# Key and value projections as seven products of quarters, on eight cores

## The diff under test

The keys of tiles 0, 1 and 2 and the values of tiles 1 and 2 are computed as seven products of 256x512 and 512x256 quarters (Strassen's form as Winograd ordered it). The other tiles keep their eight. GpSimd makes the four sums of token quarters for each of tiles 2, 1 and 0 and the four sums of weight quarters for keys and for values, in place in the loaded buffers. Products that are added on the way stay in a PSUM bank and accumulate (`STARTS`); three intermediate results per tile go to a float32 buffer `kept` by ScalarE, VectorE adds three others onto it, ScalarE makes the high part of the sum and GpSimd its low part. Loads are quarters (2 blocks x 4 chunks of 128) in place of blocks. The first four units run as two pairs by halves of the sum over the width: both units' first half, then both second halves. Queries come ahead of keys in the first part. 19 weights of the later units and of the output projection are split whole on GpSimd, in three operations each. Keys and values keep 2 tiles instead of 4, and what lay in their room has moved. The gating of the first half of the attention output is done on GpSimd. Units, splits and sums are placed by tables of ticks, 5 to a step.

```diff
+PRODUCTS = [(("x", 0, 0), ("w", 0, 0)), (("x", 0, 1), ("w", 1, 0)), (("S", 2), ("T", 2)), (("S", 1), ("T", 1)),
+            (("S", 3), ("T", 3)), (("S", 4), ("w", 1, 1)), (("x", 1, 1), ("T", 4))]
+NPROD = len(PRODUCTS)
+KEPT = {0: 0, 2: 1, 3: 2}
+ADDED = {1: 0, 4: 2, 5: 1}
+RESULT = {1: (0, 0), 4: (1, 1), 5: (0, 1), 6: (1, 0)}
+STARTS = (0, 1, 3)
-UNITS_PRE = [("v", 0, 3, 0), ("v", 1, 3, 0), ("v", 0, 3, 1), ("v", 1, 3, 1), ("k", 0, 3), ("k", 1, 3), ("k", 2, 3), ("k", 3, 3),
-             ("q", 0), ("q", 1), ("k", 0, 2)]
+UNITS_PRE = [("v", 0, TOP, 1), ("v", 1, TOP, 1), ("v", 0, TOP, 0), ("v", 1, TOP, 0), ("q", 0), ("q", 1),
+             ("k", 0, TOP), ("k", 1, TOP), ("k", 2, TOP), ("k", 3, TOP)] + grown("K", 2, range(3))
+PAIRED = (0, 2)
+SPLIT_BY_POOL = [('wo', 5), ('wo', 0), ('wo', 3), ('w1', 7, 2), ('w1', 2, 0), ('w1', 4, 1), ('w1', 1, 0), ('w1', 1, 1), ('wo', 4), ('w1', 0, 3), ('w1', 0, 1), ('w1', 4, 0), ('w1', 0, 0), ('wo', 7), ('w1', 3, 1), ('w1', 7, 0), ('wo', 6), ('w1', 2, 1), ('w1', 1, 3)]
...
         @block.tensor
+                _, t, number = unit
+                x_name, w_name = PRODUCTS[number]
+                tokens, columns_of = operands(operand(x_name, t)), operands(operand(w_name, G_K if kind == "K" else G_V))
+                first, second = (columns_of, tokens) if kind == "K" else (tokens, columns_of)
+                starts = number in STARTS
+                for s in range(2):
+                    for c in range(4):
+                        for m, (a, b) in enumerate(three_of(first, second)):
+                            prods.append((slice(s * HW, (s + 1) * HW), a[:, s, c, :], b[:, :, c, :],
+                                          starts and (s, c, m) == (0, 0, 0), (c, m) == (3, 2)))
                 return prods
...
             for u in range(NPRE):
-                for piece in range(PIECES):
...
+                if u in PAIRED:
+
+                    for first in (0, PIECES // 2):
+                        for v in (u, u + 1):
+                            for piece in range(first, first + PIECES // 2):
+                                unit_piece(v, piece)
...
         @block.scalar
+                if kind in "KV" and unit[2] in KEPT:
...
+                    nc.scalar.activation(kept[:, KEPT[unit[2]], :], src[:, :], ACT.Copy, scale=PROJ_SCALE)\
+                        .then_inc(proj_free[bank(u)], 1)
+                    return
...
         @block.vector
+                if unit[0] in "KV" and unit[2] in ADDED:
...
+                    stt(out=at, in0=src[:, :], scalar=PROJ_SCALE, in1=at, op0=ALU.mult, op1=ALU.add)\
+                        .then_inc(proj_free[bank(u)], 1)
...
         @block.gpsimd
+            def combine(item):
...
+                nc.gpsimd.tensor_tensor(place_of(parts(raw_of(item))[-1]), place_of(parts((name, item[1], *a))[-1]),
+                                        place_of(parts((name, item[1], *b))[-1]), OPS[op]).then_inc(combined, 1)
+            def sum_low(u):
...
+                nc.gpsimd.tensor_tensor(lo, like(kept[:, ADDED[unit[2]], :], lo), hi, ALU.subtract)\
+                    .then_inc(pool_low_done, 1)
+            def split(item):
...
+                nc.gpsimd.tensor_scalar(hi, view, split_scale(i), None, ALU.mult).then_inc(pool_scaled, 1)
+                nc.gpsimd.tensor_scalar(view, view, split_scale(i), None, ALU.mult).then_inc(pool_scaled, 1)
+
+                pool.wait_ge(pool_scaled, 2 * done)
+                nc.gpsimd.tensor_tensor(lo, view, hi, ALU.subtract).then_inc(pool_split_done, 1)
...
             for n in range(NS):
+                background(point(n, 0))
+                background(point(n, 1))
                 weights_low(n)
```

More of the change, by code:

```diff
@@ L134 @@
[L134 to L158, removed]
@@ new lines, with grown @@
+TOP = NKT - 1
+def grown(kind, t, products=range(NPROD)):
+    return [(kind, t, m) for m in products]
+UNITS_PRE = [("v", 0, TOP, 1), ("v", 1, TOP, 1), ("v", 0, TOP, 0), ("v", 1, TOP, 0), ("q", 0), ("q", 1),
+             ("k", 0, TOP), ("k", 1, TOP), ("k", 2, TOP), ("k", 3, TOP)] + grown("K", 2, range(3))
+SCORES_AHEAD_OF = len(UNITS_PRE) - 2
+PAIRED = (0, 2)
+BLOCKS = [('K', 2),
+          ('V', 2),
+          ('K', 1),
+          ('V', 1),
+          ('K', 0),
+          ('v', 0, 0, 1),
+          ('za', 0),
+          ('v', 0, 0, 0),
+          ('bz', 1),
+          ('bz', 0),
+          ('bz', 2),
+          ('za', 1),
+          ('bz', 3),
+          ('c', 0),
+          ('h', 0),
+          ('c', 1),
+          ('h', 1),
+          ('v', 1, 0, 1),
+          ('c', 2),
+          ('h', 2),
+          ('c', 3),
+          ('h', 3),
+          ('v', 1, 0, 0),
+          ('o', 0),
+          ('o', 1)]
@@ L186, with columns @@
 LAST_CHUNKS = list(range(CHUNKS + HP, 2 * CHUNKS))
[L187 to L197, removed]
+def columns(unit):
+    kind = unit[0]
+    return {"K": DCH // 2 * 3 * 2 * HW, "V": DCH // 2 * 3 * 2 * HW, "c": DCH * 3 * OWN_H, "h": DCH * 3 * OWN_H,
+            "o": len(EARLY_CHUNKS) * 3 * BANK}.get(kind, DCH * 3 * BANK)
@@ new lines, in fill_halves, with point, after_unit @@
+def fill_halves():
+    pieces = iter([(u, k) for u in range(NPRE, NU) for k in range(PIECES)])
+    return [[next(pieces) for _ in range(count)] for count in HALF_PIECES]
+FILLS = fill_halves()
+POINTS = 5
+def point(n, k):
+    return POINTS * n + k
+def after_unit(u):
+    return POINTS * (u - NPRE)
+BEGIN = {u: after_unit(u) - 1 for u in range(NPRE)}
+END = {u: after_unit(u) for u in range(NPRE)}
+HALF_OF_END = {}
+EARLY_POINTS = 2
+for _h, _pieces in enumerate(FILLS):
+    _first, _count = (0, EARLY_POINTS) if _h % 2 == 0 else (EARLY_POINTS, POINTS - EARLY_POINTS)
+    _total, _done = sum(columns(UNITS[u]) for u, _ in _pieces), 0
+    for _u, _k in _pieces:
+        if _k == 0:
+            BEGIN[_u] = point(_h // 2, _first + _count * _done // _total)
+        _done += columns(UNITS[_u])
+        if _k == PIECES - 1:
+            END[_u] = max(point(_h // 2, _first + min(_count - 1, _count * _done // _total)) + LATER.get(UNITS[_u], 0),
+                          END[_u - 1])
+            HALF_OF_END[_u] = _h
@@ new lines, in unit_of, with taken_at @@
+def unit_of(*name):
+    return UNITS.index(name)
+for _u, _unit in enumerate(UNITS[NPRE:], NPRE):
+    if _unit[0] == "K":
+        assert HALF_OF_END[_u] <= 2 * (step_of(0, SUB * _unit[1] + SUB - 1) - 2), _unit
+    if _unit[0] == "V":
+        assert HALF_OF_END[_u] <= 2 * (step_of(0, SUB * _unit[1] + SUB - 1) + 1), _unit
+    if _unit[0] == "v":
+        assert HALF_OF_END[_u] <= 2 * (step_of(_unit[1], SUB * _unit[2] + 2 * _unit[3] + 1) + 1), _unit
+def taken_at(tick):
+    return [u for u in range(NU) if END[u] == tick]
@@ new lines, in summed_at @@
+def summed_at(tick):
+    return [u for u in range(NU) if UNITS[u][0] in "KV" and UNITS[u][-1] in ADDED
+            and END[u] + (POINTS if END[u] < 0 else 1) == tick]
+TICKS = [after_unit(u) for u in range(-1, NPRE)] + [point(n, k) for n in range(NS) for k in range(POINTS)]
+HI_ORDER = [u for tick in TICKS for u in
+            [v for v in taken_at(tick) if UNITS[v][0] in "qkv" or (UNITS[v][0] in "KV" and UNITS[v][-1] == NPROD - 1)]
+            + summed_at(tick)]
+POOL_LOWS = [u for tick in TICKS for u in summed_at(tick)]
@@ new lines, in hi_count, with pool_low_count @@
+def hi_count(u):
+    return HI_ORDER.index(u) + 1
+def pool_low_count(u):
+    return POOL_LOWS.index(u) + 1
+RAW = 6
+KV_TILES = 2
+X_PIECE = DCH // 4
+OPS = {"add": ALU.add, "subtract": ALU.subtract}
+KV_ROOMS, X_ROOMS, OWN_ROOMS = range(RAW, RAW + 4), range(RAW + 4, RAW + 8), range(RAW + 8, RAW + 12)
+W_OF = {G_K: 0, G_V: NPROD}
+X_SLOT = 2 * NPROD
+X_RING = 10
+SLOTS = X_SLOT + X_RING
+Z_SLOTS, MIX_SLOTS = slice(0, 4), slice(4, 6)
+PARTED = (("x", TOP, 1, 0), ("w", G_V, 0, 0))
+PART_CHUNKS = (slice(0, 2), slice(2, 4))
@@ L200, in needs_of, with parts, operand @@
+def parts(item):
+    return [item + (i,) for i in range(len(PART_CHUNKS))] if item in PARTED else [item]
+def operand(name, t_or_g):
+    return (name[0], t_or_g, *name[1:])
 def needs_of(unit):
     kind = unit[0]
+    if kind in "KV":
+        a, b = PRODUCTS[unit[2]]
+        return [(0, parts(operand(a, unit[1])) + parts(operand(b, G_K if kind == "K" else G_V)))]
     if kind == "q":
-        own = [("own", i) for i in range(DCH // X_PIECE)]
-        return [(0, own + [load for i in range(2) for load in w_loads(G_Q, 2 * unit[1] + i)])]
+        own = [("own", i) for i in range(4)]
+        return [(0, own + [("w1", G_Q, 2 * unit[1] + i) for i in range(2)])]
@@ L213, in needs_of @@
[L213 to L216, removed]
+        _, g, t, i = unit
+        second = ("w2", G_V, 0, 1) if t == 0 and g == 1 else ("w", G_V, 0, g)
+        a, b = parts(("x", t, i, 0)), parts(second)
+        return [(0, a[:1] + b[:1]), (PIECES // 4, a[1:] + b[1:]), (PIECES // 2, [("x", t, i, 1), ("w", G_V, 1, g)])]
@@ L230, in x, with items_of, w1, quarters @@
[L230 to L235, removed]
```

(246 more changed lines are left out.)

412 lines of the change are left out of this document (203 added, 209 removed), and 61 rows, old and new, of tables (FILL, SPLITS, X_PLACES).

## What the kernel has to compute

```python
proj = einsum('bsd,de->bse', x, w_in)                 # 1024 -> 8 x 512
b_c, c_c, h_c, z_c, q, k, v, z_a = split(proj, 8)
conv_out = silu(z_c) * b_c * causal_conv3(c_c * h_c)
z = q @ k.T / 8                                       # per head
w = exp(log_sigmoid(z) - sum_of_softplus(z)_between)  # strictly causal
attn_out = silu(z_a) * (w @ v)
out = LayerNorm(2 ** 0.25 * x + concat(conv_out, attn_out) @ w_out)
```

## Baseline

| what | before |
|---|---|
| time, median of 3 | 334.48 us |
| span of the profiled execution, slowest core | 333.6 us |
| spans of the 8 cores | 331.1 to 333.6 us |
| TensorE matmul busy | 315.5 us (95%), 2878 matmuls |
| VectorE busy | 218.0 us (65%) |
| ScalarE busy | 184.7 us (55%) |
| GpSimd busy | 54.2 us (16%), 50 instructions |
| read from memory, per core | 32.68 MB |
| mean granted TensorE clock, by core | 0.978 to 0.984 |

### One profiled run, no edit

The page is one execution under the profiler, slowest core; times in us unless marked ns, Lnnn a source line. Parts: engine busy times, 40 slices in busy tenths (PEclk is TensorE's granted clock), DMA queues, the critical chain, the costliest instruction groups (busy, mean ns, idle before and its releaser), DMA issues.

```text
span 333.6 us, 6739 instructions; the slowest of 8 cores (331.1 to 333.6 us)
## 1 busy us (share of the span) xinstructions
PE 315.5 (95%) x2878; PEld 211.3 (63%) x2878; DVE 218.0 (65%) x337; ACT 184.7 (55%) x252; POOL 54.2 (16%) x50
## 2 busy tenths in 40 slices
PE   6399999999999999999999999999999998999991
PEld 2188645854488857688885587557866475774440
DVE  3465465656743584563476597568879999787066
ACT  3445264446644565556648648955776657765221
POOL 3100000000011101012101101221522132333202
PEclk9589999999999999999999999999999999999997
DMA  5999930053450121112321532111033512000003
GB/s 144 297 304 330 314 144 0 2 172 110 168 186 2 63 67 63 63 44 85 128 83 46 190 103 103 49 65 63 2 128 126 192 64 66 2 1 2 0 2 126
DMA packets 11839, 34.17 MB, mean 102 GB/s; under 512 B 1568, under 2 KB 3104, under 8 KB 11808
## 3 DMA queue, kind: packets, MB, share of 16 engines
q1 hardware_dynamic: 11808, 33.73, 31.1%
HBM read 32.68 MB, written 1.05 MB: 101 GB/s over the span
## 4 chain that ended last, share of the span: by engine, by line
PE 75%; DVE 15%; ACT 3%; DMA 3%; issue 2%; SPq 1%; POOL 0%; DVEq 0%; ACTq 0%
PE proj L700 61%; DVE w_lo L999 4%; PE arg L748 4%; PE arg L726 3%; PE o_acc L777 3%; DMA raw<-in_w_blocks_dram 3%; DVE sp L1067 2%; PE arg L814 2%; PE sums L742 1%; DVE sp L1038 1%; ACT wt_hi L916 1%; DVE sp_lo L1044 1%; SPq L598 1%; ACT w_hi L843 1%; DVE stats L1186 1%
## 5 line engine op out<-in xcount | busy, mean ns | idle before, releaser
L1246 POOL TENSOR_TENSOR wt_lo<-wt,wt_hi 128x640 f16<-128x640 f32 (+11 forms) x24 | 41.4, 1726 | 230.8 <-ACT wt_hi L916 230.8
L700 PE MATMUL proj<-w_hi,xt_hi 128*128 128x256 f16 x256 | 70.9, 277 | 7.4 <-DVE w_lo L999 7.4
L700 PE MATMUL proj<-w_hi,xt_lo 128*128 128x256 f16 x256 | 70.8, 277 | 0.0
L700 PE MATMUL proj<-w_lo,xt_hi 128*128 128x256 f16 x256 | 70.8, 277 | 0.0
L700 PE MATMUL proj<-xo_hi,w_hi 128*128 128x256 f16 (+1 forms) x192 | 53.3, 277 | 0.0
L700 PE MATMUL proj<-xo_lo,w_hi 128*128 128x256 f16 (+1 forms) x192 | 53.2, 277 | 0.0
L700 PE MATMUL proj<-xo_hi,w_lo 128*128 128x256 f16 (+1 forms) x192 | 53.2, 277 | 0.0
L700 PE MATMUL proj<-xt_hi,w_hi 128*128 128x512 f16 x128 | 48.6, 380 | 0.5 <-ACT u_conv L863 0.5
L700 PE MATMUL proj<-xt_lo,w_hi 128*128 128x512 f16 x128 | 48.5, 379 | 0.0
L700 PE MATMUL proj<-xt_hi,w_lo 128*128 128x512 f16 x128 | 48.5, 379 | 0.0
L999 DVE SCALAR_TENSOR_TENSOR w_lo<-raw,w_hi 128x1024 f16<-128x1024 f32 (+2 forms) x31 | 37.6, 1241 | 5.2 <-POOL w_hi L1256 3.6
(11 more groups left out here) (118 smaller groups left out, 506.7 us busy)
## 6 DMA issues: line engine op xcount, KB each, us to landing
raw<-in_w_blocks_dram SPq DMA_DIRECT2D x20, 512.0 KB, 4.5
raw<-in_x_blocks_dram SPq DMA_DIRECT2D x8, 512.0 KB, 5.7
raw<-in_w_out_dram SPq DMA_DIRECT2D x8, 512.0 KB, 4.0
v_all<-in_x_blocks_dram SPq DMA_DIRECT2D x4, 512.0 KB, 9.2
k_all<-in_w_blocks_dram SPq DMA_DIRECT2D x4, 512.0 KB, 12.6
v_all<-in_w_blocks_dram SPq DMA_DIRECT2D x4, 512.0 KB, 13.2
raw<-in_x_own_dram SPq DMA_DIRECT2D x4, 288.0 KB, 13.6
k_all<-in_x_blocks_dram SPq DMA_DIRECT2D x2, 512.0 KB, 11.2
```

Source lines behind the costliest of these rows:

```text
L700: last = mm(proj[bank(u)][:, cols], lhs, rhs, start=start, stop=stop, skip_group_check=True)
L1246: nc.gpsimd.tensor_tensor(seen(wt_lo[:, n % 2, :], n), seen(wt[:, :], n), seen(wt_hi[:, n % 2, :], n), ALU.subtract).then_inc(wtl_done, 1)
```

## A guess before measuring

TensorE was taken to bound the kernel: 334.5 - 12.8 (fewer products) + 0.8 (smaller matmuls) - 2 (earlier start) + 2.5 (GpSimd lateness, VectorE sharing, last output-weight split) = 323 us, range 314 to 332.

## On the chip

New time over old: 1.188, so slower.

The changed kernel takes 1.188 times the time of before (95% interval 1.184 to 1.191): 397 us against 334.5. The profiled execution took 398.21 us, with a span of 396.5 us.

The account below looks back on a forecast made before the run.

Parts of the forecast that it names:

- Five tiles give 12.8 us, the 256-column shape costs nearly nothing: TensorE, key and value tiles: seven products instead of eight save 12.8 us; 256-column key matmuls cost 0.3 to 1 us.
- GpSimd stays under its span: GpSimd: added sums, low parts and splits of 42, 16 and 120 us still fit; 2.5 us added for lateness and others.
- The first products wait 3 us for their sums: Kernel start: first products wait 3 us for GpSimd's operand sums; counted only in the slower case of about 338 us.
- Loading halves of rows and running the first units in pairs gives 2 us: Kernel start: TensorE gets 5 us of work for three quarters of data, regaining 2 of its 7.4 us wait.
- The strongest way to the other side: Late steps: GpSimd splits of 6.4 us hold TensorE about 1 us in each of 14; about 338 us, slower 0.10.

## Afterwards

### Why the prediction was wrong

The forecast was 323 us, faster; the kernel took 397. The main cause is the 19 whole splits on GpSimd. With them given back to ScalarE and VectorE, and the rest of the change kept, the kernel took 347.4 us, so moving them to GpSimd cost 50 of the 63 us.

- **"Five tiles give 12.8 us, the 256-column shape costs nearly nothing": right in mechanism, too large in size.** TensorE's busy time fell by 9.5 us, from 315.5 to 306.0, where 12 were forecast, in the kernel whose splits and sums were made on a sixteenth of their columns. That kernel took 326.4 us, 8.5 less than before, but with work left out that any complete kernel does. With the splits in full on ScalarE and VectorE and only the sums thin it took 338.8 us, 1% more than before. So TensorE's gain exists, and no run shows a complete kernel that keeps it.

- **"GpSimd stays under its span", with 2.5 us for its lateness: the step that failed.** It had two errors. One is the price. One split was taken as 3 x 2.13 us from a two-input subtraction; it measured 3.00 + 2.84 + 2.21 = 8.05 us, 153 us in all in place of 120. The other is that 232 us of work were held against a span of 323. Seventeen of the 19 splits, 137 us of GpSimd, stand in the last 15 steps. Six of these steps hold two, 16 us of GpSimd, and a step took about 10 us before. GpSimd was busy 78.8 of 80 us from 250 to 330 us, and 109.5 of 111 up to the last step at 361 us, and set the pace. The link to TensorE is one buffer: ScalarE may not write a step's weights before GpSimd has read the last ones, and it waited 43.1 us for that, against 5.4 with the splits back. TensorE's next scores wait for ScalarE in turn. Leaving out one of the three operations of each split, 54 us of GpSimd work, took 38 us off the time (397 to 359.0 us). So this is a matter of GpSimd's throughput, not of a fixed delay per split.

- **"The first products wait 3 us for their sums", given only on the other side: too small, and for another reason.** The splits of two query weights held TensorE for 10.7 us at 43 us into the kernel; giving these two alone back to ScalarE and VectorE took 13 us off (384.2 us). The operand sums cost 8.4 to 8.6 us more (347.4 to 338.8 us with the sums made thin, and 334.8 to 326.4 with the splits thin as well). By the trace they did that less by being late than by slowing VectorE, whose splits took up to 3.4 us beside them and 1.22 without; no run takes the two apart. By the Trainium skill, GPSIMD Engine Reference, section Key points, GpSimd shares its SBUF interfaces with VectorE and contends with instructions of two SBUF inputs there; the trace agrees, as a VectorE operation with one input in PSUM kept its 0.68 us inside one of the same sums.

- **"Loading halves of rows and running the first units in pairs gives 2 us": right ahead of the first wait.** TensorE's sustained work started at 10.6 us in place of 14.9; the wait for the query weights then took that back. No run changed this part alone.

- **The strongest way to the other side was named: a split ahead of a step's low weights. It was given 338 us** by 1 us in each of 14 steps. That priced a delay, where the queue was over-full. Even at the forecast's 6.4 us a split, two splits are 12.8 us of GpSimd in a step of 10.

TensorE's clock fell as well, to 0.71 to 0.79 from 210 us on the slowest core, where TensorE kept stopping to wait; with the splits back on ScalarE and VectorE it was 0.96 or more up to 330 us. So it looks like a consequence. It is no large cause by what the cores show, though no run takes its share apart: the core with the highest mean clock, 0.929, has a span of 389.5 us, and the slowest, at 0.862, one of 396.5. On core 1, from 250 to 290 us, the clock was 0.97 and GpSimd as full, with TensorE idle for a quarter of the stretch; its clock fell to 0.86 behind it, and its span was 393.9 us:

```profile
core 1: us, PE busy (x) PEld busy (x) DVE busy (x) ACT busy (x) POOL busy (x), PEclk, DMA share, GB/s
250.00:290.00 40.00, 29.41 (x287) 21.32 (x285) 19.00 (x35) 19.74 (x26) 39.67 (x17) 0.97 0.32 106
```

What stays open: with the splits back on ScalarE and VectorE the kernel took 347.4 us, and with the splits thin 334.8. The 12.6 us between them are the price of these splits on ScalarE and VectorE. Most of it falls late: from step 18 to step 23 the first of these took 54.0 us, the second 44.9 and the kernel before 48.9. That the two engines now also keep, add and split the products' results may be why, which is not shown; nor was it tried which of the two sets the price. The 8.5 us lost behind the last step were not taken apart either: the granted clock was 0.78 there on the slowest core, and GpSimd's last split ended at 377.0 us, 16 behind the start of step 23's masked sums.

### What to carry to other kernels

A saving on the bounding engine is worth only what the helpers leave of it: set each helper's added work against the stretch in which it runs, step by step, and not against the span. An engine that is idle on average, here GpSimd at 16%, can be the bound of a quarter of the kernel once its work comes in one place, above all when a single buffer ties it to the next step. Price an operation by a row of the same form and kind, and ask what else it slows.

### What the runs showed of the hardware

- On GpSimd, scaling 1024 float32 columns by a constant took at least 2.76 us (mean 3.00 with a float16 result, 2.84 in place), longer than subtracting two tensors of that size, 2.12 us at least and 2.21 in the mean. The operation with fewer inputs was the slower one.
- VectorE and GpSimd slowed each other when both read two SBUF tensors: a VectorE low part of 1.22 us stretched to 2.7 to 3.4 us beside GpSimd's sums, and a sum of 2.35 us to 3.12 us, while a VectorE operation with an input in PSUM was not slowed (0.68 us).
- The granted clock was 1.00 from 95 to 250 us on all 8 cores, with TensorE busy throughout, both before and in the kernel with thin splits and sums. By the distances between starts, a 256-column matmul came every 109 ns in both kernels and a 512-column one every 216 ns before, so the smaller shape cost about 1% a column.
